# The first two modulation slices multiplied on TensorE from the raw weights, and the first norm's result split by halves

## The diff under test

For slices 0 and 1 VectorE's multiply-adds and the sums over the partitions are gone. TensorE multiplies each raw chunk itself: 16 fp32 matmuls a chunk, each with a 128 x 128 block of the weights as the stationary side and one column of the activated c as the moving side, summed in PSUM over the four chunks of a slice. Chunks 0 to 4 go ahead of the norm's turning, 5 to 7 behind it. The buffers of these chunks are freed by a counter of their own. The load of x moves from behind the fourth chunk to behind the second. The first norm's result is evacuated and split half by half of the channels (first both token tiles of channels 0 to 511), with the first weight chunk's `rest` between the two halves. The pair of columns of lambda is taken after the first linear.

```diff
@@ -148,8 +151,8 @@
         n_norm[0] += 1
         for t in range(T):
             plan.job(f"norm{n}.{t}", "dve", counted=False)
-            for half in range(2 if splits else 0):
-                plan.split(f"norm{n}.{t}{half}")
+        for t, half in (HALVES_FIRST if n == 0 else TILES_FIRST) if splits else ():
+            plan.split(f"norm{n}.{t}{half}")
 
     def plan_linear(name, w, cols, evac, n0=0, rows=KD):
         for j in range(cols // NT):
...
@@ -527,9 +530,12 @@
                     sp.dma_start(dst, src).then_inc(landed_sem, 16)
 
             for n, (_, _, parts) in enumerate(plan.seq):
-                if n == 4:
+                if n == 2:
                     sp.dma_start(x[:, :, :], a["x"][0].rearrange("(t p) n -> p t n", p=P)).then_inc(sem("x_landed"), 16)
-                load(n, n + 1 - RAW, landed[n % RAW], parts)
+                if n < EARLY + RAW:
+                    load(n, n + 1 - RAW, landed[n % RAW], parts, freed=sem("mods_multiplied"))
+                else:
+                    load(n, n + 1 - RAW - EARLY, landed[n % RAW], parts)
             eg = a["moe_w_gate_3"][0].rearrange("e (c p) n -> p (e c) n", p=P)
             eu = a["moe_w_up_3"][0].rearrange("e (c p) n -> p (e c) n", p=P)
             ed = a["moe_w_down_3"][0].rearrange("e (c p) n -> p (e c) n", p=P)
...
@@ -694,8 +700,9 @@
                     square(x[:, t, :], squares[:, t, 1:2])
                 for t in range(T):
                     root(t, int(t == 0), False)
-                for t in range(T):
-                    turned_split(0, t)
+                feed(1)
+                for t, half in HALVES_FIRST:
+                    split(f"norm0.{t}{half}", 4 * half, 4 * half + 4, slice(t * P, (t + 1) * P))
 
             def norm_of_product(n, name, twice=False, splits=True):
 
...
@@ -967,7 +974,7 @@
                 acc, cond = accumulator(i), cact if k < 2 else pcol("c_2", 0, 8)
                 dve.wait_ge(landed[n % RAW], 32 * (n // RAW + 1))
                 if q == 0 and i >= 2:
-                    dve.wait_ge(sem("mod_summed"), mod_part(*SLICES[i - 1]))
+                    wait(dve, sem("mod_summed"), mod_part(*SLICES[i - 1]) - 2)
                 if q > 0:
                     dve.wait_ge(rests_done, last_mod[0])
                 for h in range(2):
...
@@ -1002,7 +1009,10 @@
             def mod_take(k, j, part=0):
 
                 e = mod_part(k, j, part)
-                dve.wait_ge(sem("mod_summed"), e + 1)
+                if k == 0 and j < 2:
+                    dve.wait_ge(sem("mods_multiplied"), 4 * j + 4)
+                else:
+                    dve.wait_ge(sem("mod_summed"), e - 1)
                 if j in (2, 5):
                     half = gbc[:, j // 3, part * NT:(part + 1) * NT]
                     dve.wait_ge(sem(f"gate_bias{k}_{j}"), 16)
...
@@ -1201,13 +1211,15 @@
                 for t in range(T):
                     scale_diagonal(t)
                 tally["squared"] += 2
-                mods_now()
                 for part in taken:
                     mod_take(*part)
-                for t, half in ((0, 0), (0, 1), (1, 0), (1, 1)):
-                    evac_turned(0, t, half, scale, shift)
-                for t, half in ((0, 0), (0, 1), (1, 0), (1, 1)):
-                    rest_turned(0, t, half)
+                for half in range(2):
+                    for t in range(T):
+                        evac_turned(0, t, half, scale, shift)
+                    if half == 0:
+                        feed(1)
+                    for t in range(T):
+                        rest_turned(0, t, half)
 
             def angles(k):
 
...
@@ -1432,12 +1444,7 @@
             for l in range(2):
                 did(dve.tensor_scalar(lamc[:, 2 + l:3 + l], pcol("subln_g", l), 1.0 - lam_init[l], None, ALU.mult))
 
-            dve.wait_ge(sem("cond_ready"), 1)
-            for n in range(4):
-                mod_chunk(n)
-            seen[0] = 4
-            dve.wait_ge(sem("lam_spread"), 1)
-            did(dve.tensor_copy(lamc[:, 0:2], tb[0][:, 0:2]))
+            seen[0] = EARLY
             norm_of_input(gs[:, 0:8], sh[:, 0:8], ((0, 0), (0, 1)))
             for l in range(2):
                 if l == 0:
...
@@ -1446,6 +1453,8 @@
                     did(dve.tensor_copy(angle, posi))
                     now()
                     angles(0)
+                    dve.wait_ge(sem("lam_spread"), 1)
+                    did(dve.tensor_copy(lamc[:, 0:2], tb[0][:, 0:2]))
                 feed(last_chunk(f"gb{l}") + 1 + AHEAD)
                 dve.wait_ge(evac["act"], plan.jobs[f"gb{l}"][4])
                 did(dve.tensor_tensor(upad[:, :, PADS:], upad[:, :, PADS:], oT[:, :, :], ALU.mult))
...
@@ -1824,7 +1833,7 @@
 
             def mod_sum(k, j, part=0):
 
-                pe.wait_ge(sem("acc_ready"), SLICES.index((k, j)) + 1)
+                pe.wait_ge(sem("acc_ready"), SLICES.index((k, j)) - 1)
                 acc = accumulator(SLICES.index((k, j)))
                 wait(pe, sem("mod_read"), bank_read(k, j, part))
                 if j in (2, 5):
```

More of the change, by code:

```diff
@@ L34 @@
 FB = 256
+EARLY = 8
+TILES_FIRST = ((0, 0), (0, 1), (1, 0), (1, 1))
+HALVES_FIRST = ((0, 0), (1, 0), (0, 1), (1, 1))
 F1 = 2816
@@ L408, in placed @@
             def placed(self, d=0):
-                return self.turn * self.per + (self.place + 1 + d)
+                return self.turn * self.per + (self.place + 1 + d - EARLY)
             def landed(self):
@@ L519, in _, with load @@
             sp.dma_start(cst[:, :, :], a["square"].rearrange("p (c n) -> p c n", n=P)).then_inc(sem("const_landed"), 16)
-            def load(place, waited, landed_sem, parts):
-                wait(sp, rests_done, waited)
+            def load(place, waited, landed_sem, parts, freed=rests_done):
+                wait(sp, freed, waited)
                 for part, src in parts:
@@ L568, in _ @@
                 c = At(MOE0 + k)
-                sp.wait_ge(rests_done, more * (E * PER) + (c.place + E * PER + 1 - RAW))
+                sp.wait_ge(rests_done, more * (E * PER) + (c.place + E * PER + 1 - RAW - EARLY))
                 for j in range(2):
@@ L983, in mod_chunk @@
                 ins.then_inc(rests_done, 1)
-                last_mod[0] = n + 1
+                last_mod[0] = n + 1 - EARLY
                 if q == 3:
-                    dve.wait_ge(rests_done, n + 1)
+                    dve.wait_ge(rests_done, n + 1 - EARLY)
                     dve.sem_inc(sem("acc_ready"), 1)
@@ L1836, in mod_sum, with mod_products @@
                 ins.then_inc(sem("mod_summed"), 1)
+            def mod_products(n):
+                j, q = n // 4, n % 4
+                ps = tb[mod_bank(0, j, 0)][:, 0:KD]
+                pe.wait_ge(landed[n % RAW], 32 * (n // RAW + 1))
+                for h in range(2):
+                    for i in range(KD):
+                        ins = pe.matmul(ps[:, i:i + 1], raw[:, n % RAW, h * D + i * P:h * D + (i + 1) * P], cact[:, 2 * q + h:2 * q + h + 1],
+                                        start=(q, h, i) == (0, 0, 0), stop=(q, h) == (3, 1), skip_group_check=True)
+                ins.then_inc(sem("mods_multiplied"), 1)
             def turn4(name, src):
@@ L2024, in _ @@
                 if l == 0:
+                    pe.wait_ge(sem("cond_ready"), 1)
+                    for n in range(5):
+                        mod_products(n)
+                    for t in range(T):
+                        turn_norm(0, t, x)
+                    for n in range(5, EARLY):
+                        mod_products(n)
+                linear(f"ga{l}", 512, turn=True, splits=(f"norm{2 * l}.10", f"norm{2 * l}.11"))
+                if l == 0:
+                    pe.wait_ge(sem("mod_read"), 2)
                     pe.wait_ge(sem("lam_rows"), 1)
                     pe.matmul(tb[0][:, 0:2], ones[0:1, :], lam4[:, 0:2], start=True, stop=True).then_inc(sem("lam_spread"), 1)
[L2027 to L2033, removed]
                 linear(f"gb{l}", 512, turn=True)
```

## The program it belongs to

```python
c_act = jax.nn.silu(c)                       # (1, 1024)
for l in range(DEPTH):
    mod = c_act @ ada_w[l] + ada_b[l]        # (1, 1024) @ (1024, 6 * 1024)
    shift1, scale1, gate1, shift2, scale2, gate2 = [
        m[:, None, :] for m in jnp.split(mod, N_MOD, axis=-1)]
    h = rms_norm(x, norm1_g[l]) * (1.0 + scale1) + shift1
    z = h @ w_in[l]
...
```

## The kernel as it stood

| what | value |
|---|---|
| time, median of 3 runs | 2640.94 us (2640.09 to 2644.82) |
| profiled execution | 2641.26 us, its span 2639.5 us |
| TensorE (matmul) busy over the span | 2412.2 us, 91% |
| VectorE busy | 2018.5 us, 76% |
| DMA share, GB/s from 10 to 20 us | 1.02, 409 |
| chunk split on VectorE (`rest`, line 960), mean | 2291 ns |
| chunk rounded on ScalarE (`head`, line 633), mean | 1912 ns |
| half split on VectorE (line 1082), 4 in | 2.48 us |
| modulation multiply-add on VectorE (line 979), mean in the first 50 us | 1284 ns |
| parameters turned on TensorE (line 2021), start | 5.22 us |
| SiLU of c on ScalarE (line 816), start and duration | 7.56 us, 0.21 us |
| x landed, by the wait that ended at it | 22.43 us |

### One profiled run, no edit

How to read it: one execution, slowest core, us unless ns; L and a number is a source line. 1 busy time by engine, 2 the same in 40 slices (tenths; PEclk the granted TensorE clock), 3 DMA queues, 4 the chain that set the end, 5 groups by cost and what they waited for, 6 DMA issues and landing times.

```text
span 2639.5 us, 32770 instructions
## 1 busy us (share of the span) xinstructions
PE 2412.2 (91%) x12021; PEld 2029.7 (77%) x12021; DVE 2018.5 (76%) x1933; ACT 1429.7 (54%) x1328; POOL 17.6 (1%) x33
## 2 busy tenths in 40 slices
PE   4976999987999898788999987999999999999997
PEld 4855788875788797686888876888888888788886
DVE  6998778698687654557454575888888889888887
ACT  2543333444443444435334454777777777777775
POOL 0000000000000000000000000000000000000000
PEclk8988999998999999898999998999999999999998
DMA  8437689533579455244555534999999999999995
GB/s 321 138 125 265 225 310 325 187 125 112 177 268 339 142 188 168 80 156 133 177 189 191 162 126 156 366 334 369 333 367 334 365 334 367 334 362 340 333 366 187
DMA packets 435138, 651.78 MB, mean 247 GB/s; under 512 B 20688, under 2 KB 324432, under 8 KB 435040
## 3 DMA queue, kind: packets, MB, share of 16 engines
q1 hardware_dynamic: 432880, 643.59, 71.7%
q0 software_dynamic: 2160, 6.85, 0.8%
HBM read 649.32 MB, written 1.05 MB: 246 GB/s over the span
## 4 chain that ended last, share of the span: by engine, by line
PE 76%; DVE 15%; ACT 4%; issue 4%; DMA 1%; SPq 0%; DVEq 0%; POOL 0%; ACTq 0%
PE pair L1768 24%; PE pair L1770 23%; PE pair L1769 23%; DVE rest L960 4%; DVE aw L1293 4%; PE tb L1934 2%; ACT head L633 1%; DVE aw L979 1%; PE pair L1853 1%; PE tb L1835 1%; DMA x<-in_x 1%; ACT aw L656 1%; DVE qkv L1488 0%; DVE hT L1073 0%; DVE gat L1699 0%
## 5 line engine op out<-in xcount | busy, mean ns | idle before, releaser
L960 DVE TENSOR_TENSOR rest<-raw,head 128x2048 fp32r<-128x2048 f32 x554 | 1267.3, 2291 | 329.7 <-ACT head L633 312.9
L633 ACT ACTIVATE head<-raw 128x2048 fp32r<-128x2048 f32 x554 | 1058.5, 1912 | 362.6 <-PE pair L1770 345.3
L1768 PE MATMUL pair<-head,hTh 128*128 128x512 f32 x1968 | 800.9, 407 | 91.8 <-issue 36.5
L1769 PE MATMUL pair<-rest,hTh 128*128 128x512 f32 x1968 | 779.9, 396 | 0.0
L1770 PE MATMUL pair<-head,hTl 128*128 128x512 f32 x1968 | 779.6, 396 | 0.0
L1768 PEld LDWEIGHTS pair<-head,hTh 128*128 128x128 f32 x1968 | 377.5, 192 | 181.4 <-issue 91.6
L1770 PEld LDWEIGHTS pair<-head,hTl 128*128 128x128 f32 x1968 | 377.1, 192 | 82.0
L1769 PEld LDWEIGHTS pair<-rest,hTh 128*128 128x128 f32 x1968 | 378.5, 192 | 75.4 <-issue 1.5
L1768 PE MATMUL pair<-head,aTh 128*128 128x512 f32 x736 | 289.0, 393 | 0.0
L1770 PE MATMUL pair<-head,aTl 128*128 128x512 f32 x736 | 286.6, 389 | 0.0
L1769 PE MATMUL pair<-rest,aTh 128*128 128x512 f32 x736 | 286.5, 389 | 0.0
(11 more groups left out here) (289 smaller groups left out, 1637.0 us busy)
## 6 DMA issues: line engine op xcount, KB each, us to landing
raw<-in_moe_w_gate SPq DMA_DIRECT2D x224, 512.0 KB, 6.0
raw<-in_moe_w_up SPq DMA_DIRECT2D x224, 512.0 KB, 7.2
raw<-in_moe_w_down SPq DMA_DIRECT2D x224, 512.0 KB, 6.7
raw<-in_w_in SPq DMA_DIRECT2D x152, 512.0 KB, 4.7
raw<-in_ada_w SPq DMA_DIRECT2D x96, 512.0 KB, 5.3
raw<-in_w_ffn_in SPq DMA_DIRECT2D x88, 512.0 KB, 5.4
raw<-in_w_ffn_out SPq DMA_DIRECT2D x44, 512.0 KB, 5.5
raw<-in_w_out SPq DMA_DIRECT2D x40, 512.0 KB, 4.8
```

What stands on the lines that cost most here:

```text
L633: act.activation(head[:, c.split, :], raw[:, c.raw, :], ACT.Copy).then_inc(heads_done, 1)
L960: dve.tensor_tensor(rest[:, c.split, :], raw[:, c.raw, :], head[:, c.split, :].bitcast(F32), ALU.subtract).then_inc(rests_done, 1)
L1768: pe.matmul(out_, lh, rh, start=start, stop=False, skip_group_check=True)
L1769: pe.matmul(out_, lh, rl, start=False, stop=False, skip_group_check=True)
```

## Measured

The kernel now needs 0.66% more time.

The changed kernel took 2659.27 us, median of 4 executions (2658.79 to 2663.58), beside 2642.86 us for the kernel before (4 executions): a ratio of 1.0066, 95% interval 1.0049 to 1.0084. Measured once more in the experiments, the same kernel took 2664.41 us beside 2641.10 us, ratio 1.0086, interval 1.0069 to 1.0103. It is slower, by 16 to 23 us. Executions of one kernel differ by some 5 us, the shorter ones with a larger granted share of TensorE's clock over the whole span (2659.05 us at 0.960, 2663.58 us at 0.956); both profiles of the changed kernel are of executions at 0.956.

The account below looks back on a forecast made before the run. One chain, modulation, norm, first linear, sets the time: products from 8.5 us, plus 57.2, minus 2.8, plus 6.6 turning, give 69.5 us; the linear starts at about 76.1, 25.6 us later. Forecast 2666 us, range 2655 to 2673.

Parts of the forecast that it names:

- a later start of the first linear: End of the opening chain: first linear starts at about 76.1 us, 25.6 us later than before.
- Two instructions to an fp32 matmul: TensorE's products: each fp32 matmul is two instructions of 0.22 us, so a chunk is 32 instructions, 7.15 us.
- The clock stayed low through the one-column products: Products before the first linear: one-column matmuls seem not to raise the clock, so they run at 1.2 GHz, eight chunks 57.2 us.
- Loads are no limit: Chunk loads feeding TensorE's products: they do not limit at the expected pace of 7.15 us a chunk.
- The way to no loss: Products raise and hold the clock, take 30 us; linear starts as before, 2639 us; chances: faster 0.03, within 0.2% 0.09.
- The turning: Turning the norm on TensorE, among the products before the first linear: adds 6.6 us.
- the fast stretch behind the turning: Products just behind the norm's turning: some 3 us at the raised clock, worth 2.8 us.
- The tail behind the products: Products' end to first linear: 0.5 slice, half of 5.19 evacuation, 2.3 first rest, 1.25 two half splits (us).
- The 4 us that the split by halves was said to save: Between products and first linear: splitting by halves saves some 4 us, already counted in the forecast.
- the halves left over: At the first linear's start: the remaining halves fit beside the first chunk's matmuls.
- The shift reaches the end: From the first linear to the kernel's end: a shift of that start reaches the end nearly whole.

## Looking back

### Why the prediction was right

The forecast was 2666 us, 25.6 us of it a later start of the first linear; measured were 2659.27 and 2664.41 us, with the start 23.3 us later in the first profile and 23.7 us in the second. The mechanism held; several sizes were off, one step was wrong for faster kernels, and the 7 us between the forecast and the first median are only in part explained.

- **Main cause.** The two slices moved from VectorE, where a chunk took about 2.6 us, to TensorE, where it takes 32 instructions of 0.213 us, 6.8 us. Together they hold TensorE for 52.7 us on the one chain that leads to the first linear, and the kernel starts that linear at 73.8 in place of 50.5 us. With the early load of x and the split by halves but with the slices still on VectorE the kernel took 2636.58 us, 4.5 us less than before; the whole change took 2664.41 us on the same chip.
- **Two instructions to an fp32 matmul.** The forecast read this from a sum of eight matmuls that the profile counts as 16. It held: 128 matmuls were 256 instructions.
- **The clock stayed low through the one-column products.** The forecast had this only from two sums of 3.5 us in the profile before, and from two linears, each of which it gave 5.3 us at the lower clock. The first linear's were in truth 5.5 us (50.49 to 55.96 us, where the step between its matmuls halves); this changed nothing in the sum. It held over a stretch ten times as long: 34.1 us without a gap at 0.213 us an instruction, and 0.214 us again at a granted 0.50 from 52 us on. Between them the clock was up from 47.6 us, late in the turning of the norm, to 51.0 us. With 128 equal columns as the moving side, and the same blocks and instructions, the step was the same 0.213 us for 4.4 us and 0.11 us from there on, and the kernel took 2643.93 us, 20.5 us less. So some 20 us of the loss are the clock, the faster turning (3.6 in place of 5.9 us) among them. What is left of the loss in that kernel is 2.8 us over the kernel before, but it also has the early x and the halves: against the kernel with these alone the wide products start the linear 4.8 us later (52.52 and 47.74 us) and cost 2643.93 - 2636.58 = 7.4 us in the medians.
- **Loads are no limit.** Right for the changed kernel (2.15 us of waiting, before the first chunk), wrong for anything faster: with half of the products left out TensorE waited 8.2 us for chunks, with the wide ones 4.0 us. The way to no loss that the forecast named, products in 30 us, would have had to wait for chunks too.
- **Sizes that were off.** An instruction was put at 0.22 us, from a row's length divided by 16; that length holds the last one's run to its end (0.352 us), and the step is 0.213 us, 2.6 us less over 256 instructions. The turning took 5.9 us (42.88 to 48.78) where 6.6 was put, as its last part ran at the higher clock. Against that, the fast stretch behind the turning was put at some 3 us and worth 2.8 us; it lasted 2.3 us of the products, and was worth 2.1: the 96 products took 18.43 us, 0.14 us of it the end of the last, where 96 steps of 0.213 us are 20.4. The products started at 8.75 us where 8.5 was put. These four, -2.6, -0.7, +0.7 and +0.25 us, are the 2.3 us by which the products and the turning ended earlier, at 67.2 us and not 69.5; that they cancel in part is luck.
- **The tail behind the products.** The forecast had 6.6 us for it; measured were 6.6 us from the last product to the linear. The 4 us that the split by halves was said to save were 4.0 us (10.6 before, 6.6 after), and the halves left over did fit beside the first chunk.
- **The shift reaches the end.** In all six profiles, of five kernels, the span ends 2587.9 to 2589.0 us after the start of the first linear, though that start lies anywhere from 47.74 to 74.19 us. The medians of the second measurement differ by 23.3 us. Those of the first differ by 16.4 us. The three executions that make them shorter (2658.79 to 2659.49 us, at a granted 0.960) were not profiled, and where they gained their 4 to 5 us stays open. So the forecast's distance from 2659.27 us is 2.3 us of a start put too late and some 4 to 5 us that no run here explains.

### What to carry to other kernels

Work that an idle engine could take is priced at that engine's real pace in that place: here TensorE was mostly idle, but an fp32 matmul with one moving column costs two weight loads, and a stream of them stayed at 1.2 GHz for 34 us, at 0.213 us a load. Before moving a product of a vector and a matrix to TensorE, count the 128 x 128 blocks, take the step between instructions from a row at each level of the clock, and ask which level the stream itself will get. If one change has several parts, time them apart: here the parts that gained 4.5 us were hidden by the one that cost over 20.

### What the runs showed of the hardware that was not expected

128 equal columns in place of one cost nothing at the slow level: the loads started 0.213 us apart in both kernels. They made the stream faster as a whole, 256 products and the turning ending at 45.9 in place of 67.2 us. The granted clock was shown as 1.00 from the start of the changed kernel while, up to 47.6 us, equal instructions went at half of the pace that followed; in the kernel with 128 columns the same is seen up to 13.0 us. In that early stretch the granted clock of the profile did not tell the pace.
